# A fourth sparse tile in a PEER layer: gathered V rows with fetched activations, all early dot products inside retrieval, and no fused expert stage

**Profiler page.** One profiled execution on the slowest core, in us unless ns is written; L12 is line 12 of the kernel. 1 busy time (PEld: TensorE's weight loads), 2 busy tenths in 40 slices (PEclk: granted clock), 3 DMA queues, 4 the chain that ended last, 5 costly groups with the idle time before them and its releaser, 6 DMA issues. The chain is left out here.

```text
span 4086.8 us, 59489 instructions
## 1 busy us (share of the span) xinstructions
PE 3711.1 (91%) x21957; PEld 3262.5 (80%) x21957; DVE 2806.8 (69%) x6307; ACT 1054.7 (26%) x1899; POOL 1436.7 (35%) x1174
## 2 busy tenths in 40 slices
PE   4999899987799799999899989999789999999996
PEld 3989788886599799999898988999766666666664
DVE  3653234445511468686799976999888888897776
ACT  4443222213411132222233332222111111111112
POOL 0120244441200000000122213556577777776552
PEclk6999899998899899999999999999999999999998
DMA  4101211113422233333399986888899999999885
GB/s 167 37 32 60 73 43 53 58 47 135 141 70 73 98 118 131 122 128 120 129 256 255 256 232 241 315 306 306 286 373 401 401 401 403 397 396 336 332 333 190
DMA packets 475079, 842.99 MB, mean 206 GB/s; under 512 B 225536, under 2 KB 293376, under 8 KB 473088
## 3 DMA queue, kind: packets, MB, share of 16 engines
q0 software_dynamic: 121680, 447.27, 29.8%
q1 hardware_dynamic: 353200, 393.06, 28.7%
HBM read 718.85 MB, written 121.37 MB: 206 GB/s over the span
## 5 line engine op out<-in xcount | busy, mean ns | idle before, releaser
L2491 PE MATMUL stored_pv<-peer_xh 128*128 128x512 f32 x1200 | 481.3, 401 | 52.0 <-DVE peer_y L2431 37.6
L2431 DVE TENSOR_TENSOR peer_y<-peer_y,stored_pv 128x512 f32<-128x512 f32 x600 | 399.9, 681 | 122.2 <-PE stored_pv L2493 122.0
L2341 POOL DMA_INDIRECT stored_rows<-in_peer_v,peer_idx x384 | 402.2, 1048 | 208.3 <-issue 114.2
L2492 PE MATMUL stored_pv<-peer_xl,peer_xh 128*128 128x512 f32 x1200 | 471.3, 393 | 0.0
L2493 PE MATMUL stored_pv<-peer_xh,peer_xl 128*128 128x512 f32 x1200 | 469.8, 391 | 0.0
L1799 PE MATMUL topk_pu<-peer_xh,topk_Uh 128*128 128x384 f32 x1152 | 388.1, 337 | 18.9 <-DVE topk_Ul L1786 18.9
L1801 PE MATMUL topk_pu<-peer_xh,topk_Ul 128*128 128x384 f32 x1152 | 387.3, 336 | 0.0
L1800 PE MATMUL topk_pu<-peer_xl,topk_Uh 128*128 128x384 f32 x1152 | 387.3, 336 | 0.0
L2491 PEld LDWEIGHTS stored_pv<-peer_xh 128*128 128x128 f32 x1200 | 226.6, 189 | 180.9 <-DVE peer_xl L2408 78.7
L2378 ACT ACTIVATE peer_xh<-stored_Vr 128x1024 fp32r<-128x1024 f32 x100 | 105.1, 1051 | 797.8 <-PE stored_pv L2493 793.6
L2493 PEld LDWEIGHTS stored_pv<-peer_xh,peer_xl 128*128 128x128 f32 x1200 | 226.8, 189 | 49.3
(11 more groups left out here) (384 smaller groups left out, 9027.4 us busy)
## 6 DMA issues: line engine op xcount, KB each, us to landing
stored_Vr<-in_peer_v SPq DMA_DIRECT2D x100, 512.0 KB, 6.7
gates<-gates_G SPq DMA_DIRECT2D x48, 1024.0 KB, 13.5
stored_C<-acts SPq DMA_DIRECT2D x100, 384.0 KB, 7.0
stored_G<-gates SPq DMA_DIRECT2D x100, 384.0 KB, 9.0
topk_Ur<-in_peer_u SPq DMA_DIRECT2D x74, 512.0 KB, 3.5
acts<-topk_act SPq DMA_DIRECT2D x144, 192.0 KB, 1.9
scan_w<-in_w_mod SPq DMA_DIRECT2D x16, 1024.0 KB, 8.0
gates_Ur<-in_peer_u POOLq DMA_DIRECT2D x28, 512.0 KB, 5.4
```

The lines of the kernel that those rows point to most:

```text
L2341: pool.indirect_dma_start(buffer(g, j), None, dram["peer_v"].rearrange("a b d -> (a b) d"), bass.IndirectOffsetOnAxis(idx[:, n:n + 1], 0)) ...
L2431: nc.vector.tensor_tensor(dst, dst, pv[r % RING][:], ALU.add).then_inc(y_added, 1)
L2491: mm(pv[r % RING][:], Ch[p][j][:, t], Vh[p][j][:, cols], start=(j == 0), stop=False)
L2492: mm(pv[r % RING][:], Ch[p][j][:, t], Vl[p][j][:, cols], start=False, stop=False)
```

**Starting point.**

| what | value |
| --- | --- |
| median of 3 runs (lowest to highest) | 4093.1 us (4092.88 to 4094.21) |
| the profiled execution, its span | 4088.49 us, 4086.8 us |
| granted TensorE clock, mean | 0.964 |
| busy: PE, DVE, ACT, POOL | 91%, 69%, 26%, 35% |
| DMA over the span, highest slice | 206 GB/s, 403 GB/s |
| everything ahead of retrieval | 0 to 1373.8 us |
| retrieval | 1373.8 to 1987.7, 614 us |
| gates | 1987.7 to 2450.5, 463 us |
| fused stage | 2450.5 to 2947.7, 497 us |
| stored stage | 2947.7 to 4049.3, 1102 us |
| final norm | 4049.3 to 4086.8, 37.5 us |

**Reference program.**

```python
def block(xb):                                  # 128 tokens
    q = (xb @ wq).reshape(T, 8, 2, 128)
    s = jnp.einsum('thpk,hpnk->thpn', q, keys)
    sv, si = lax.top_k(s, 16)
    cand = (sv[:, :, 0, :, None] + sv[:, :, 1, None, :]).reshape(T, 8, 256)
    cv, ci = lax.top_k(cand, 16)
    i1, i2 = ...                                # picked keys of the two halves
    e = (i1 * 128 + i2).reshape(T, 128)
    gate = jax.nn.softmax(cv, axis=-1).reshape(T, 128)
    act = jax.nn.gelu(jnp.einsum('ted,td->te', u_tab[e], xb))
    return jnp.einsum('te,ted->td', gate * act, v_tab[e])
```

**Modification.** There are now four sparse tiles. Tile 3 gathers its V rows as tiles 0 to 2 do, but its 128 activations per token are fetched, as single floats, from the dense activations that lie in DRAM, since the U blocks still cover six tiles. Retrieval makes 12 U blocks a tile and all 384 dot products of tiles 0 to 2 (48 in each of tiles 1 to 8, at seven places between the steps of the top-k, from four row buffers), and its loops are unrolled. The gates stage makes 4 U blocks in each of five tiles, has no dots, and ScalarE makes one in four of its scaled one-hot rows. All 128 blocks are then stored, and the fused stage is gone. The stored stage has 64 pairs of 10 output pieces (two of them stay in PSUM across all pairs), 128 groups of gathered V rows, two a pair, 128 fetches of activations, three a pair, and ScalarE spreads the coefficients for four groups at a time.

```diff
+SPARSE = PICKED + 1
+WIDE = TILES - SPARSE
+TW = WIDE * P
+LEAD = SPARSE * P
...
-TOPK_AHEAD, TOPK_RING = 8, 4
+TOPK_AHEAD, TOPK_RING = 12, 4
 GATE_AHEAD, GATE_RING = 4, 2
-GATE_DOTS, EARLY_DOTS, EARLY_RATE, LATE_RATE = 64, 256, 14, 4
-EXTRA = 4
-MADE = TILES * TOPK_AHEAD + DENSE * GATE_AHEAD + EXTRA
+TOPK_DOTS = PICKED * SLOTS
+MADE = TILES * TOPK_AHEAD + WIDE * GATE_AHEAD
+assert MADE == P
...
# stage_topk
+        ug = [st.sb(f"ug{i}", [P, D]) for i in range(4)]
...
+        PLACES = 7
+        LOW_AT = [i * PLACES // A for i in range(A)]
+        PER_TILE = TOPK_DOTS // (TILES - 1)
+
+        def dots_at(t, place):
+
+            if t == 0:
+                return range(0)
+            cut = lambda p: (t - 1) * PER_TILE + PER_TILE * p // PLACES
+            return range(cut(place), cut(place + 1))
...
+            def u_rows(n):
+                if n % SLOTS == 0:
+                    pool.wait_ge(idx_made, n // SLOTS + 1)
+                if n >= len(ug):
+                    pool.wait_ge(dotted, n - len(ug) + 1)
+                which = idxU[:, n // SLOTS, n % SLOTS:n % SLOTS + 1]
+                pool.indirect_dma_start(ug[n % len(ug)][:], None, dram["peer_u_rows"],
+                                        bass.IndirectOffsetOnAxis(which, 0)).then_inc(ug_in[n % len(ug)], 16)
...
+                for place in range(PLACES):
+                    for n in dots_at(t, place):
+                        if n + len(ug) < TOPK_DOTS:
+                            u_rows(n + len(ug))
...
                     for i in range(A):
                         if LOW_AT[i] == place:
                             ahead.low(dve, t * A + i, i)
+                    for n in dots_at(t, place):
+                        dot(n)
...
# stage_gates
-                    for j in range(TG):
-                        slot = lambda which: core.slotT[:, which, bass.ds(t * P + (FIRST + b * TG + j), 1)]
+                    for j in range(MINE):
+                        slot = lambda which: core.slotT[:, which, bass.ds(t * P + (LEAD + b * TG + j), 1)]
                         last = nc.vector.tensor_scalar(scaled[i][:, j, :], iota[:], slot(1), slot(0), ALU.is_equal, ALU.mult)
                     last.then_inc(hot, 1)
-                    if dot_after(t, b):
-                        dot(dot_of(t, b))
...
+            def distance(n):
+                if n > 0:
+                    act.wait_ge(fourth_made, n)
+                nc.scalar.activation(apart[:], iota[:], ACT.Abs, scale=-1.0, bias=core.slotT[:, 1, slot(n)]).then_inc(apart_made, 1)
...
# stage_stored
-    PAIRS = blocks // 2
-    NY, YC, RING = DENSE * 2, D // 2, 5
-    GROUPS_G = STRIP * PICKED
+    PAIRS = P // 2
+    NY, YC, RING = WIDE * 2, D // 2, 4
+    KEPT = range(2, NY, 5)
...
+    GROUPS_G = STRIP * SPARSE
...
+    FETCHES = 3
...
+            def act_of(n):
+                pool.indirect_dma_start(fetched[:, n:n + 1], None, dram["acts"].rearrange("a b t -> (a b t)").unsqueeze(1),
+                                        bass.IndirectOffsetOnAxis(idxA[:, n:n + 1], 0)).then_inc(acts_in, 16)
...
-                stage_topk(core, xh, xl)
-                stage_gates(core, xh, xl, picked, dots, idxU)
+                stage_topk(core, xh, xl, dots, idxU)
+                stage_gates(core, xh, xl, picked, idx, idxA)
             y = pr.sb("y", [P, TILES, D])
-            idx = pr.sb("idx", [P, FIRST], U32)
-            stage_experts(core, xh, xl, y, MADE, picked, idx, dots, idxU)
-            stage_stored(core, xh, xl, y, MADE, picked, idx, dots, idxU)
+            stage_stored(core, xh, xl, y, picked, idx, dots, idxA)
```

More of the change, by code:

```diff
@@ L1855, in stage_topk @@
         mark = st.sb("mark", [P, 1])
+        number = st.sb("number", [P, SLOTS])
+        row = st.sb("row", [P, TOPK_DOTS // SLOTS, D])
+        ug = [st.sb(f"ug{i}", [P, D]) for i in range(4)]
         pt = st.psum("pt", [P, 3, P])
@@ L1859, in stage_topk @@
         ahead = Ahead(core, st, R, 2, 0, xh, xl)
-        LOW_AT = [i * 7 // A for i in range(A)]
+        PLACES = 7
[6 more added lines that the diff above has]
+            return range(cut(place), cut(place + 1))
         s_in = st.sem("s_in")
+        ug_in = [st.sem(f"ug_in{i}") for i in range(len(ug))]
+        row_in, dotted, idx_made = st.sem("row_in"), st.sem("dotted"), st.sem("idx_made")
         iota_done = st.sem("iota_done")
@@ L1875, in _ @@
             ahead.load(sp, 1, 1)
+            sp.dma_start(row[:].rearrange("p g d -> p (g d)"), dram["rows"][:, 0:TOPK_DOTS // SLOTS * D]).then_inc(row_in, 16)
             with sp.Fori(0, TILES) as t:
@@ L1886, in _, with scores @@
             nc.gpsimd.iota(rank[:], [[0, PH], [0, 2], [P, K]], base=0, channel_multiplier=0).then_inc(iota_done, 1)
-            with pool.Fori(0, TILES) as t:
+            def scores(t):
                 pool.wait_ge(scores_used, t + 1)
-                pool.dma_start(s[:], dram["scores"][bass.ts(t, P), :].rearrange("t (h n) -> t h n", n=P)).then_inc(s_in, 16)
+                pool.dma_start(s[:], dram["scores"][t * P:(t + 1) * P, :].rearrange("t (h n) -> t h n", n=P)).then_inc(s_in, 16)
+            def u_rows(n):
[6 more added lines that the diff above has]
+                                        bass.IndirectOffsetOnAxis(which, 0)).then_inc(ug_in[n % len(ug)], 16)
+            scores(0)
+            for t in range(TILES):
+                if t == 1:
+                    for n in range(len(ug)):
+                        u_rows(n)
+                for place in range(PLACES):
+                    for n in dots_at(t, place):
+                        if n + len(ug) < TOPK_DOTS:
+                            u_rows(n + len(ug))
+                    if place == 1 and t + 1 < TILES:
+                        scores(t + 1)
         @block.vector
@@ L1893, in _, with dot @@
             v = nc.vector
-            TILE_COUNT = 6 + 16 + 32 + 16 + 16 + 2 + 8 + 16 + 8 + 8 + 4 + 4 + 4 + 2 * 2 + 2
+            done = [0]
+            def dot(n):
+                i = n % len(ug)
+                dve.wait_ge(ug_in[i], 16 * (n // len(ug) + 1))
+                v.scalar_tensor_tensor(out=ug[i][:], in0=ug[i][:], scalar=1.0, in1=row[:, n // SLOTS, :], op0=ALU.mult, op1=ALU.mult,
+                                       accum_out=dots[:, n // SLOTS, n % SLOTS:n % SLOTS + 1]).then_inc(dotted, 1)
             def tile(t):
-                done = [0]
                 def step(ins):
@@ L2004, in _ @@
             dve.wait_ge(iota_done, 1)
-            with dve.Fori(0, TILES) as t:
+            dve.wait_ge(row_in, 16)
+            for t in range(TILES):
                 tile(t)
@@ L2065, in _, with stage_gates @@
             turn(TILES - 1)
-def stage_gates(core, xh, xl, picked, dots, idxU):
+def stage_gates(core, xh, xl, picked, idx, idxA):
     nc, dram = core.nc, core.dram
@@ L2087, in stage_gates @@
         one = [st.sb(f"one{i}", [P, TG, P]) for i in range(2)]
[L2088 to L2095, removed]
+        MINE = TG - 1
+        FOURTH = 4
+        scaled = [st.sb(f"scaled{i}", [P, MINE, P]) for i in range(2)]
+        fourth = [st.sb(f"fourth{i}", [P, P]) for i in range(FOURTH)]
+        apart = st.sb("apart", [P, P])
+        minus = st.sb("minus", [P, TW // TG])
+        BLOCKS = WIDE * A
         G = [st.sb(f"G{i}", [P, P, HALF]) for i in range(2)]
@@ L2113, in _ @@
                 ahead.load(pool, n, n)
[L2114 to L2123, removed]
+            for t in range(WIDE):
                 for b in range(BANKS):
-                    if b in LOW_AT:
+                    if b in LOW_AT and t * A + (LOW_AT.index(b) + RAWS) < BLOCKS:
                         ahead.load(pool, t * A + (LOW_AT.index(b) + RAWS), LOW_AT.index(b))
[L2127 to L2132, removed]
         @block.vector
@@ L2137, in _ @@
             dve.wait_ge(iota_done, 1)
[L2138 to L2151, removed]
+            nc.vector.scalar_tensor_tensor(out=picked[:, 1, :], in0=core.slotT[:, 1, 0:LEAD], scalar=float(P),
+                                           in1=core.slotT[:, 2, 0:LEAD], op0=ALU.mult, op1=ALU.add).then_inc(kept, 1)
+            nc.vector.tensor_copy(picked[:, 0, :], core.slotT[:, 0, 0:LEAD]).then_inc(kept, 1)
+            dve.wait_ge(kept, 2)
+            nc.vector.tensor_copy(idx[:], picked[:, 1, :]).then_inc(kept, 1)
+            dve.wait_ge(kept, 3)
+            nc.vector.scalar_tensor_tensor(out=picked[:, 1, FIRST:LEAD], in0=picked[:, 1, FIRST:LEAD], scalar=float(TD),
+                                           in1=iota[:], op0=ALU.mult, op1=ALU.add).then_inc(kept, 1)
+            dve.wait_ge(kept, 4)
+            nc.vector.tensor_copy(idxA[:], picked[:, 1, FIRST:LEAD]).then_inc(kept, 1)
+            for t in range(WIDE):
                 for b in range(BANKS):
@@ L2171, in _ @@
             pe.sem_inc(used, RING)
[L2172 to L2177, removed]
+            with pe.Fori(0, WIDE) as t:
                 for b in range(BANKS):
@@ L2180, in _ @@
                     pe.wait_ge(hot, t * BANKS + (b + 1))
```

(204 more changed lines are left out.)

308 lines of the change are left out of this document (25 added, 283 removed).

**Estimate beforehand.** The prediction took retrieval to become VectorE bound and gates to run at TensorE's pace. Retrieval +597, gates -108, fused stage -475 and last stage +98 sum to +112 us; it forecast 4200 us, between 4040 and 4310, with 0.75 for slower.

**Effect.** The kernel now needs 3.7% more time.

The changed kernel takes 4243.8 us (median of 4 runs, 4239.2 to 4246.6) against 4093.0: a ratio of 1.0367, 95% interval 1.0351 to 1.0384, so 151 us slower. Its profiled execution spans 4244.8 us against 4086.8: 158 us more, since it was the slowest of its four and the one before was a short one (4088.5). The stages of the table add up to these 158 us.

| stage | before | after | difference |
| --- | --- | --- | --- |
| ahead of retrieval | 1373.8 us | 1372.8 us | -1 |
| retrieval | 614 us | 1283.6 us | +670 |
| gates | 463 us | 318.4 us | -145 |
| fused stage | 497 us | none | -497 |
| stored stage | 1102 us | 1230.2 us | +129 |

A forecast was written before the change was run, and what follows sets the result against it.

The forecast's parts named there:

- retrieval would change from TensorE's pace to VectorE's: Retrieval: VectorE needs 111 us a tile with 48 dots, TensorE 100 us with 12 U blocks, so VectorE binds.
- a burst of seven dots over four buffers loses 3 to 4 us: Retrieval: fifth dot waits about 3 us for its row; a tile takes about 137 us, the stage grows 597 us.
- the issue at 1.67 us: Retrieval: GpSimd's issue of one gathered U row takes 1.67 us; the row takes 6.0 us to land.
- 68 us of TensorE's work a tile: Gates: without the dots TensorE sets the pace, 5 x 68 + 15 us, a saving of 108 us.
- -475 + 98 = -377 us: Fused stage (497 us) goes but some 20 us of its start stays, -475; stored stage about 1200 against 1102, +98.
- The last stage's pace of 17.7 us a pair of blocks: Stored stage: 20.4 us a pair less two output pieces of 1.36 us, times 64 pairs, 1133 us.
- The way to the other side: Rows land in 4.1 us, retrieval tile 118 us, last stage TensorE-bound at 1155 us, total about 4010; chance of faster 0.20.

**Why the prediction was right.**

The main cause, shown: all 384 dot products were put into retrieval, where VectorE with its top-k had 51.3 us of work in a tile of 66.9 us, and there they set the pace. Retrieval grew by 670 us, more than the gates (145 us less) and the fused and stored stages together (368 us less) gave back. With the dots left out, the changed kernel takes 3887.7 us instead of 4243.8, and nearly all of the difference lies in retrieval; so there they cost 356 us, more than twice the 151 us by which the change lost. Of these, 176 us go when seven row buffers take the place of four (4067.9 us; the kernel before took 4089.7 beside it); another 40 go when the dots run on resident buffers without gathers (4027.7 us). The remaining 140 are VectorE's work with the dots where it is longer than TensorE's (111.0 us a tile against 100.7, 82 us in eight tiles), 55 us of waits for U blocks, and a rest.

- The forecast said retrieval would change from TensorE's pace to VectorE's, with 111 us of VectorE work a tile. The trace has 900.9 / 8 = 112.6 us of it, against 12 x 8.36 = 100 us for TensorE.
- It said that a burst of seven dots over four buffers loses 3 to 4 us, about 3 of them at the fifth dot, since a row lands in 6.0 us. Rows landed in 6.2 us (median), and 252.9 us over 56 bursts make 4.5 us each. This is the term that was mis-sized: with it a tile took 145.7 us, not 137, and retrieval grew by 670 us, not 597. The fifth dot waited less than forecast, 2.1 us in the mean. The sixth and the seventh, for which the forecast left up to 1 us, waited 2.4 us a burst: their gathers were issued 2.0 and 2.3 us behind the one before, against a dot every 1.15 us, and in 102 of 104 cases GpSimd had waited for no dot but for the end of its last issue. The forecast had the issue at 1.67 us; with the 0.3 us that lie between two issues this is the 2.0 that was measured, but its sum gave the later dots too little for it.
- It gave the gates 68 us of TensorE's work a tile, a saving of 108 us; they took 318.4 us, 145 less. TensorE does bind there (309 of 318 us busy), but a tile takes about 62 us. The forecast doesn't say how it came to 68. The kernel before had a lower price to show: 16 gate products that wait for nothing took 1.70 us there and 1.71 after, so 256 of them with four U blocks of 8.36 us make about 61 us. Before, TensorE also waited there for VectorE and made 4 extra U blocks.
- It gave the fused stage and the stored stage together -475 + 98 = -377 us; they came to -497 + 129 = -368 us, two errors of 22 and 31 us that partly cancel. The last stage's pace of 17.7 us a pair of blocks was nearly met by the last 21 pairs, 374.4 / 21 = 17.8 us, and missed while activations are fetched: 791.8 / 42 = 18.9 us. With the fetches left out these pairs took 18.0.
- The two larger errors, +73 in retrieval and -37 in the gates, partly cancel too, so that the total of +112 us against +151 (158 by the profiled executions) looks better than its terms. That much of it is luck.
- The way to the other side that the forecast named, rows that land in 4.1 us, did not come about: 4.3 us was the minimum and 6.2 the median. But the other side was close by another way: with seven buffers the rows land no sooner (6.8 us), and the kernel is 0.5% faster than before.

The Trainium skill, "DMA: Bandwidth & Descriptors", section "Anatomy of one DMA — SWDGE (gpsimd) path", fits a transfer from GpSimd as 2.0 us and the bytes at 436 GB/s, which for 512 KB gives an estimate of 3.2 us. The trace does not agree for these indirect gathers: 4.3 us at least and 6.2 us in the median from the start of the issue to landing, with up to four under way. The Trainium skill, "Perfetto Trace Analysis", section "Optimization Strategy", says that a gap which repeats on the engine that should be full can mean too few buffers. The runs agree: the gaps before the fifth to seventh dot of a burst, 252.9 us in all, fell to 34.2 us with three more buffers.

**What to carry to other kernels.**

Work moved to an engine with idle time is free only up to that idle time in the stage it is moved to: here 15.6 us a tile was idle, the four added blocks made 29 more (33.4 us less 4.6 for their low parts), and 55 us of dots were added. Where such work comes in bursts from a ring of buffers that is shorter than the burst, two things are to be priced: the first item beyond the ring waits for the rest of a landing (2.1 us here), and each one behind it for the pace at which the engine can issue, if that is slower than the pace of use (2.0 to 2.3 us against 1.15 here). A ring as long as the burst took 219 of the 253 us of these waits away. When a wait is taken away, look for the next one on that engine and follow it to its source: here waits for the U blocks' high parts took back 55 us, and behind them stood TensorE.

**What the runs showed of the hardware.**

- Gathers of 128 rows of 4 KB landed in 6.2 us (median) with four buffers and in 6.8 us with seven, while the DMA's rate in the stretch rose from 254 to 298 GB/s; it had room that the ring of four did not use. The gathers for the sixth and the seventh dot of a burst were issued 2.0 and 2.3 us (median) behind the one before on GpSimd, in issues of 0.9 to 2.0 us with 0.3 us between them.
- TensorE's granted clock in retrieval was a mean of 0.88 of 2.4 GHz where it waited for VectorE (busy 903 of 1165 us), so part of that time lay at the lower level of 1.2 GHz, and 1.00 where it was busy without a break in the run without dots. With four buffers VectorE set the pace: of its 265 us of idle time only 5.6 went to U blocks.
- A fetch of 128 single floats costs GpSimd an issue much like that of 128 rows of 4 KB: 0.95 us (median) against 0.94, so three of them a pair take 2.8 us of GpSimd's time in 18.9 for 1.5 KB. The fetches in the trace of the changed kernel, issue ns (least, median, most):

```profile
L2399 POOL DMA_INDIRECT stored_fetched<-acts,peer_idxA x128: 940/949/1402, 3025.5 to 3816.7; - x128
```
